# Expert weights in pieces of four adjacent rows, tokens transposed by every fourth column

## The chip, the core and the metric

The kernel runs on one core of a Trainium2 chip. The metric is the device time of one execution in microseconds (us). Work is spread over TensorE (PE; its weight loads are listed apart as PEld), VectorE (DVE), ScalarE (ACT), GpSimd (POOL), SyncE (SP) and 16 DMA engines that move data between the chip's main memory and the on-chip memory of 128 partitions. All data is 32-bit floating point but for small helpers.

## The reference

One step of a decoder layer for 256 prompt tokens and 64 sample tokens (320 together, 1024 wide): a projection, a convolution branch and a gated delta-rule branch, their merge, and then a mixture of experts in which each token takes 4 of 32 experts. The change touches the experts and the router ahead of them:

```python
logits = (h @ router_w).astype(jnp.float32) + router_b.astype(jnp.float32)
top_logit, top_idx = lax.top_k(logits, TOP_K)
gate = jax.nn.softmax(top_logit, axis=-1)
...
def expert_block(args):
    xe, e = args
    gu = xe @ w_gate_up[e] + b_gate_up[e]      # 1024 x 2048 per expert
    gt, up = jnp.split(gu, 2, axis=-1)
    gt = jnp.minimum(gt, SWIGLU_LIMIT)
    up = jnp.clip(up, -SWIGLU_LIMIT, SWIGLU_LIMIT)
    act = (up + 1.0) * (gt * jax.nn.sigmoid(SWIGLU_ALPHA * gt))
    return act @ w_down[e] + b_down[e]         # 1024 x 1024 per expert
...
return jnp.einsum('nk,nkd->nd', gate.astype(y.dtype), y)
```

Each expert has 8 MB of w_gate_up and 4 MB of w_down; all 32 together are 384 MB, and each is read once.

## The kernel before

The front part (projection, convolution, delta rule, merge, router) fills the first 440 us. Then a loop over the 32 experts runs, two experts per turn of the loop (p = 0 and 1), with an instruction stream of its own on each engine and counting semaphores between them.

For an expert, TensorE does this in order (lines 1115 to 1159). `up` (line 1052) multiplies up to 64 tokens by w_gate_up in 64 matmuls of 512 columns, two of them side by side in the array; the sum over 1024 input features runs in 8 steps k of 128 features, each with the features of one step on the 128 partitions. `gather` (line 1026) picks the tokens of the next expert with a 0/1 matrix; their 1024 features come out as two halves c of 512 columns. ScalarE copies them to `xt`. `turn_x` (line 1034) transposes them in four pieces of 128 columns, so that features lie on partitions; VectorE multiplies by the norm's weights `g2` on the way out. VectorE and ScalarE meanwhile make the activation `actb`; four transposes (line 1131) turn it in the same way. `down` (line 1066) multiplies it by w_down in 32 matmuls. In a transpose here the data is the operand that is loaded into the array as weights, and an identity matrix is streamed past it. Every second expert, `combine` (line 1073) adds the weighted results to the tokens. If more than 64 tokens chose an expert, an additional block of 32 slots goes through the same weights (`late_up`, `late_down`).

Feature f of a token stands in step k = f // 128 on partition f % 128. Weights, transposed tokens, `g2` (parameter g2, laid out by `chunks` on the host) and the router's weights `rw` all keep this layout; `turn_h2` (line 955) transposes all tokens for the router with it, and `route` (line 961) multiplies.

The weights are loaded from SP's queue, in transfers of 2 MB: four per w_gate_up (`load_gu`, line 354), two per w_down (`load_dn`, line 359). There are two buffers for w_gate_up and one for w_down. `refill` (lines 386 to 409) sets their order: when a quarter of `up` of expert e is done, the same quarter of expert e + 2 is issued; when `down` of expert e is done, w_down of expert e + 1 is issued. SP's queue is served in this order, so a w_down load stands behind the quarters issued ahead of it. `up` waits for each quarter, `down` for each half.

## Time and profile before

| | |
|---|---|
| median of 3 runs (lowest, highest) | 1472.78 us (1467.16, 1473.17) |
| span of the profiled execution | 1469.6 us |
| mean granted clock of TensorE | 0.954 |
| busy: PE / PEld / DVE / ACT / POOL | 92% / 42% / 33% / 15% / 4% |
| chain of waits: PE / DMA / DVE | 72% / 21% / 3% |
| of it, DMA of w_down | 19% |
| moved by DMA | 445.24 MB, 303 GB/s over the span |

The span runs from the first to the last instruction of one execution; the profiled execution's own time is this span, and the timed runs lie from 2.4 us below it to 3.6 us above. The chain of waits is followed back from the last instruction: at each step to what released it. A share in it is no promise: of a transfer's share only that part is lost in which the engine behind it stood still.

### The profile page before, as it was taken

Reading aid. Unit: us, or ns where it says so; the run is one execution under the profiler, and the core shown is the slowest. Engines: PE = TensorE matmul, PEld = TensorE weight load, DVE = VectorE, ACT = ScalarE, POOL = GpSimd, SP = SyncE. Lnnn points to the kernel's source line nnn. Section 1 sums busy time; section 2 is a strip of 40 time slices with the busy share of each in tenths; the row PEclk is TensorE's granted clock in tenths of the full one; section 3 lists DMA queues with packets and bytes.
Section 4 is the critical chain, followed back from the end, with each engine's and each line's share of the span. In section 5 each row is a group of like instructions: output and inputs, shape, how many; then the busy total and the mean of one; then the engine's idle time right before and its main releaser. Section 6 shows DMA issues by size and latency. Waiting matters only on the chain.

```text
span 1469.6 us, 17321 instructions
## 1 busy us (share of the span) xinstructions
PE 1355.2 (92%) x6202; PEld 621.0 (42%) x6203; DVE 487.8 (33%) x1237; ACT 216.7 (15%) x364; POOL 51.8 (4%) x50
## 2 busy tenths in 40 slices
PE   6997998998979999999999999999899998999895
PEld 4775766896443333333333333333333333333331
DVE  2597636333554123222322132132122221221223
ACT  2111152210021101111110111111101111010102
POOL 5302001000000000000000000000000000000000
PEclk9999998987978999999999999999999999999898
DMA  9748312013469899999987999999999999999731
GB/s 228 184 137 89 100 58 58 1 58 130 175 256 421 358 416 417 419 418 417 417 345 291 418 418 418 418 416 418 420 418 416 418 418 418 417 417 418 293 128 36
DMA packets 83066, 445.24 MB, mean 303 GB/s; under 512 B 6400, under 2 KB 7312, under 8 KB 50048
## 3 DMA queue, kind: packets, MB, share of 16 engines
q1 hardware_dynamic: 79600, 435.64, 75.7%
q0 software_dynamic: 2720, 7.13, 1.9%
q10 hardware_dynamic: 720, 2.12, 0.6%
q8 instruction: 18, 0.29, 0.1%
q14 instruction: 8, 0.07, 0.0%
HBM read 440.47 MB, written 4.39 MB: 303 GB/s over the span
## 4 chain that ended last, share of the span: by engine, by line
PE 72%; DMA 21%; DVE 3%; issue 1%; ACT 1%; SPq 0%; ACTq 0%; DVEq 0%
PE ps L1052 20%; DMA arena<-in_w_down 19%; PE ps L1066 15%; PE ps L710 10%; PE ps L1026 5%; PE ps L1073 4%; PE ps L927 2%; DMA arena<-in_w_main 2%; PE ps L920 1%; PE ps L814 1%; PE ps L749 1%; PE ps L694 1%; PE ps L847 1%; PE ps L838 1%; PE ps L1034 1%
## 5 line engine op out<-in xcount | busy, mean ns | idle before, releaser
L1052 PE MATMUL ps<-arena 128*64 128x512 f32 (+1 forms) x2176 | 463.8, 600 | 0.0
L1066 PE MATMUL ps<-arena 128*64 128x512 f32 (+1 forms) x1088 | 255.5, 622 | 32.6 <-DMA arena<-in_w_down 21.1
L1052 PEld LDWEIGHTS ps<-arena 128*64 128x64 f32 (+1 forms) x2176 | 153.9, 137 | 290.9 <-issue 285.6
L1537 DVE TENSOR_SCALAR arena<-ps 128x512 f32<-128x512 f32 (+1 forms) x34 | 23.5, 692 | 645.4 <-PE ps L1052 645.4
L710 PE MATMUL ps<-arena 128*128 128x320 f32 x576 | 159.1, 439 | 15.1 <-DMA arena<-in_w_main 9.5
L1066 PEld LDWEIGHTS ps<-arena 128*64 128x64 f32 (+1 forms) x1088 | 77.4, 141 | 194.8 <-issue 161.0
L710 PEld LDWEIGHTS ps<-arena 128*128 128x128 f32 x576 | 110.9, 193 | 63.0 <-issue 18.2
L1026 PE MATMUL ps<-arena 128*64 128x512 f32 (+3 forms) x420 | 104.4, 615 | 6.7 <-DVE arena L1514 6.7
L1552 DVE TENSOR_TENSOR arena<-arena,ps 128x512 f32<-128x512 f32 (+1 forms) x114 | 73.0, 681 | 59.0 <-PE ps L1073 58.4
L1073 PE MATMUL ps<-arena 128*128 128x512 f32 (+3 forms) x228 | 87.7, 610 | 5.2 <-ACT arena L633 1.4
L643 ACT ACTIVATE arena<-arena 128x512 f32<-128x512 f32 x32 | 20.2, 631 | 438.4 <-DVE arena L1537 438.4
L1026 PEld LDWEIGHTS ps<-arena 128*64 128x64 f32 (+3 forms) x420 | 26.9, 135 | 77.2 <-issue 68.5
L1225 DVE SCALAR_TENSOR_TENSOR arena<-arena 128x256 f32<-128x256 f32 x120 | 57.8, 482 | 0.0
L655 ACT ACTIVATE arena<-ps 64x512 f32<-64x512 f32 x32 | 18.9, 592 | 258.3 <-PE ps L1066 258.3
L1073 PEld LDWEIGHTS ps<-arena 128*128 128x128 f32 (+3 forms) x228 | 29.4, 170 | 51.7 <-issue 45.8
L1532 DVE TENSOR_TENSOR arena<-ps,arena 128x256 f32<-128x256 f32 (+1 forms) x70 | 25.9, 412 | 42.7 <-PE ps L1034 30.8
L1228 DVE SCALAR_TENSOR_TENSOR arena<-arena 128x64 f32<-128x64 f32 x120 | 33.7, 281 | 0.0
L648 ACT ACTIVATE arena<-ps 128x512 f32<-128x512 f32 x32 | 19.2, 599 | 88.1 <-PE ps L1131 62.4
L1034 PE MATMUL ps<-arena 128*128 128x128 f32 x132 | 21.2, 284 | 11.2 <-ACT arena L646 11.2
L1520 DVE TENSOR_SCALAR arena<-arena 128x64 f32<-128x64 f32 (+3 forms) x108 | 30.4, 310 | 0.6
L1034 PEld LDWEIGHTS ps<-arena 128*128 128x128 f32 x132 | 15.4, 143 | 35.3 <-ACT arena L646 25.3
L927 PE MATMUL ps<-arena 128*128 128x512 f32 x64 | 28.5, 598 | 1.3 <-DVE arena L1387 1.3
(286 smaller groups left out, 1006.3 us busy)
## 6 DMA issues: line engine op xcount, KB each, us to landing
arena<-in_w_gate_up SPq DMA_DIRECT2D x128, 2048.0 KB, 24.5
arena<-in_w_down SPq DMA_DIRECT2D x64, 2048.0 KB, 20.7
arena<-in_w_main SPq DMA_DIRECT2D x40, 512.0 KB, 4.0
arena<-in_w_merge_out SPq DMA_DIRECT2D x1, 3072.0 KB, 10.2
arena<-in_w_conv_out POOLq DMA_DIRECT2D x1, 2048.0 KB, 15.5
arena<-in_w_delta_out SPq DMA_DIRECT2D x1, 2048.0 KB, 8.4
out_delta_s<-arena POOLq DMA_DIRECT2D x1, 2048.0 KB, 19.6
arena<-in_xT SPq DMA_DIRECT2D x1, 1280.0 KB, 6.9
```

What stands on the lines that cost most here:

```text
L710: i = pe.matmul(ps[:, j, 0:N], wring[:, j, k], hT[:, k], start=(k == 0), stop=(k == KD - 1))
L927: i = pe.matmul(ps[0:P, 2 * t + c, :], mixed[:, k, tok(t)], wm[k][:, c * 512:(c + 1) * 512], start=(k == 0), stop=(k == KD - 1))
L1026: m = pe.matmul(ps[slots * c:slots * (c + 1), 3, :], pk[rows(t), t, 0:slots], h2_of(t)[:, c * 512:(c + 1) * 512], start=(t == 0), stop=(t ...
L1034: return pe.transpose(out, rows_in, ident)
L1052: m = pe.matmul(outs[q], tokens[:, k % 4, k // 4], w[:, k, q * 512:(q + 1) * 512], start=False, stop=(k == KD - 1))
L1066: m = pe.matmul(ps[slots * c:slots * (c + 1), 2, :], actT[:, k % 4, a:a + slots], dn[:, k, c * 512:(c + 1) * 512], start=(k == 0), stop=(k ...
L1073: m = pe.matmul(combined(t, c), g(c)[:, tok(t)], y(c), start=True, stop=True)
L1225: stt(out=cacc[:, j, 0:NP], in0=cext[:, j, bass.ds(w, NP)], scalar=dw_w[:, j, bass.ds(w, 1)], in1=cacc[:, j, 0:NP], op0=ALU.mult, op1=ALU. ...
L1228: stt(out=seqs(cacc[:, j]), in0=cext_s[:, j, :, bass.ds(w, TS)], scalar=dw_w[:, j, bass.ds(w, 1)], in1=seqs(cacc[:, j]), op0=ALU.mult, op1 ...
L1520: ts(out(t), iot(rows(t)), pos[rows(t), t, bass.ds(e, 1)], gates[rows(t), t, bass.ds(e, 1)], ALU.is_equal, ALU.mult)
L1532: i = tt(out[:, :, c], src[:, :, c], over(g[:, :, c].unsqueeze(2), P, 4, slots), ALU.mult)
L1552: tt(part, part, combined(t, c), ALU.add).then_inc(done, 1)
```

## The change

In a half of 512 rows, feature f now stands on partition f // 4, in step f % 4: partition p holds the four adjacent rows 4p to 4p + 3 of each half of a weight matrix. A transfer of w_gate_up takes two adjacent rows of 8 KB per partition, one of w_down four adjacent rows of 4 KB: 16 KB in one piece per partition either way. The tokens follow: step j of a half is made by a transpose of every fourth column from j on (`spread`), for the gathered tokens, the activation, the late blocks and the router's tokens. `g2` is laid out to match on the host, and the router's weights are loaded in two transfers, one per half, so that the count on their semaphore is 128 instead of 112. Sizes, order and count of the expert transfers stay.

```diff
+        def spread(a, k):
+
+            return a[:, (k // 4) * 512:(k // 4 + 1) * 512].rearrange("r (p j) -> r p j", j=4)[:, :, k % 4]
...
-            sp.dma_start(rw, router_w.rearrange("(k p) n -> p k n", p=P)).then_inc(sem("ld_rw"), 16)
+            for c in range(2):
+                sp.dma_start(rw[:, 4 * c:4 * c + 4], router_w[c * 512:(c + 1) * 512].rearrange(
+                    "(p j) n -> p j n", j=4)).then_inc(sem("ld_rw"), 16)
...
             def load_gu(e, p, parts=range(KD // 2)):
                 for r in parts:
-                    sp.dma_start(gu[p][:, 2 * r:2 * r + 2], w_gate_up[bass.ds(e, 1), 2 * r * P:2 * (r + 1) * P, :]
-                                 .rearrange("o (k p) n -> p (o k) n", p=P)).then_inc(sem(f"ld_gu{p}_{r}"), 16)
+                    c, j = r // 2, 2 * (r % 2)
+                    rows_of_half = w_gate_up[bass.ds(e, 1), c * 512:(c + 1) * 512, :].rearrange("o (p j) n -> p (o j) n", j=4)
+                    sp.dma_start(gu[p][:, 2 * r:2 * r + 2], rows_of_half[:, j:j + 2]).then_inc(sem(f"ld_gu{p}_{r}"), 16)
 
             def load_dn(e):
                 for r in range(2):
-                    sp.dma_start(dn[:, 4 * r:4 * r + 4], w_down[bass.ds(e, 1), 4 * r * P:4 * (r + 1) * P, :]
-                                 .rearrange("o (k p) n -> p (o k) n", p=P)).then_inc(sem(f"ld_dn{r}"), 16)
+                    sp.dma_start(dn[:, 4 * r:4 * r + 4], w_down[bass.ds(e, 1), r * 512:(r + 1) * 512, :]
+                                 .rearrange("o (p j) n -> p (o j) n", j=4)).then_inc(sem(f"ld_dn{r}"), 16)
...
-                    i = pe.transpose(out, h2_of(t)[:, k * P:(k + 1) * P], ident[rows(t), rows(t)])
+                    i = pe.transpose(out, spread(h2_of(t), k), ident[rows(t), rows(t)])
...
-                    m = turn(ps[:, 3, j * 2 * slots:(j + 1) * 2 * slots], xt[0:2 * slots, j * P:(j + 1) * P])
+                    m = turn(ps[:, 3, j * 2 * slots:(j + 1) * 2 * slots], spread(xt[0:2 * slots], j))
...
-                        m = pe.transpose(ps[:, 0, j * P:(j + 1) * P], actb[:, j * P:(j + 1) * P], ident)
+                        m = pe.transpose(ps[:, 0, j * P:(j + 1) * P], spread(actb, j), ident)
...
-    par = {"g1": chunks(i["norm1_g"][0]), "g2": chunks(i["norm2_g"][0]),
+    par = {"g1": chunks(i["norm1_g"][0]), "g2": i["norm2_g"][0].reshape(2, P, 4).transpose(1, 0, 2).reshape(P, KD),
```

SP's issues between the front part and the loop, before (the last numbers are the transfer's shape, partitions first; neighbouring dimensions that are contiguous on both sides are joined):

```order
L342 DMA arena<-in_router_w 128x8x32
L346 DMA arena<-in_consts 128x128 x2
L346 DMA arena<-in_consts 128x8
L346 DMA arena<-in_consts 128x33
L347 DMA arena<-in_params 128x32
L349 DMA arena<-in_b_down 32x1024
L354 DMA arena<-in_w_gate_up 128x2x2048 x3
L359 DMA arena<-in_w_down 128x4x1024 x2
L354 DMA arena<-in_w_gate_up 128x2x2048 x5
```

And the same place after:

```order
L347 DMA arena<-in_router_w 128x128 x2
L352 DMA arena<-in_consts 128x128 x2
L352 DMA arena<-in_consts 128x8
L352 DMA arena<-in_consts 128x33
L353 DMA arena<-in_params 128x32
L355 DMA arena<-in_b_down 32x1024
L362 DMA arena<-in_w_gate_up 128x4096 x3
L366 DMA arena<-in_w_down 128x4096 x2
L362 DMA arena<-in_w_gate_up 128x4096 x5
```

One more issue stands here for router_w, and both kinds of expert transfers have one run of 4096 elements per partition. Nothing else moves, and the loop's transfers stand in the same order with the same shapes as these; TensorE, VectorE, ScalarE and GpSimd have the same instructions in the same order.

## Rows read from the trace of the kernel before

**Rows 1.** The page's slices: 40 equal parts of the span, busy tenths, GB/s.
```profile
PE   6997998998979999999999999999899998999895
...
DMA  9748312013469899999987999999999999999731
GB/s 228 184 137 89 100 58 58 1 58 130 175 256 421 358 416 417 419 418 417 417 345 291 418 418 418 418 416 418 420 418 416 418 418 418 417 417 418 293 128 36
```

**Rows 2.** Chain of waits in order of time: start us, us, what.
```profile
450.72 15.44 PE ps L1052 x64
...
481.71 13.73 PE ps L1052 x64
...
742.15 13.73 PE ps L1052 x64
...
802.01 13.73 PE ps L1052 x64
...
829.30 13.73 PE ps L1052 x64
...
885.87 13.73 PE ps L1052 x64
...
1029.68 25.30 DMA arena<-in_w_down
...
1059.80 25.30 DMA arena<-in_w_down
...
1360.32 13.73 PE ps L1052 x64
```

**Rows 3.** Stretches: length, busy us of PE, PEld, DVE, ACT, POOL, PEclk, DMA share, GB/s.
```profile
802.00:1000.00 198.00, 190.83 (x895) 69.32 (x892) 48.60 (x115) 26.44 (x43) 0.00 (x0) 1.00 1.02 418
1000.00:1350.00 350.00, 327.98 (x1490) 114.21 (x1486) 83.24 (x190) 44.48 (x70) 0.00 (x0) 0.98 1.02 418
```

**Rows 4.** Line 359 (w_down): who waited for it, us, times.
```profile
  PEld ps L1066: 33.1, 21
```

**Rows 5.** DMA from 1046 to 1054 us, then from 1055.1 to 1059.7 us.
```profile
DMA packets 824, 3.31 MB, mean 414 GB/s; under 512 B 27, under 2 KB 27, under 8 KB 812
...
DMA packets 255, 1.96 MB, mean 426 GB/s; under 512 B 16, under 2 KB 16, under 8 KB 16
```

**Rows 6.** Instructions in order of time: start, us, engine, line, operation, idle before.
```profile
1049.91 3.65 PE L1066 MATMUL ps<-arena 128*64 128x512 f32 x16 [2.25 <-DMA arena<-in_w_down]
...
1055.03 3.65 PE L1066 MATMUL ps<-arena 128*64 128x512 f32 x16 [1.46 <-DMA arena<-in_w_down]
```

**Rows 7.** DMA queue of SP from 0 to 3 us (xT): packets, MB, share.
```profile
q1 hardware_dynamic: 22, 0.23, 32.6%
```

**Rows 8.** Single lines: duration ns min/median/max, first and last start, forms.
```profile
L1131 PEld LDWEIGHTS ps<-arena x128: 139/141/143, 472.7 to 1440.8; 128*128 128x128 f32 x128
...
L1135 PEld LDWEIGHTS ps<-arena x48: 136/139/143, 499.7 to 1441.3; 128*128 128x128 f32 x32, 64*128 64x128 f32 x16
L1135 PE MATMUL ps<-arena x48: 272/273/273, 499.8 to 1441.3; 128*128 128x128 f32 x32, 64*128 64x64 f32 x16
...
L694 PEld LDWEIGHTS ps<-arena x72: 182/189/334, 221.8 to 348.6; 128*128 128x128 f32 x48, 64*128 64x128 f32 x24
...
L866 PEld LDWEIGHTS ps<-arena x64: 186/192/333, 313.4 to 323.0; 128*128 128x128 f32 x64
```

**Rows 9.** Instructions in order of time, two places.
```profile
406.36 1.87 PE L961 MATMUL ps<-arena 128*128 128x32 f32 x16
...
876.12 0.47 PEld L1131 LDWEIGHTS ps<-arena 128*128 128x128 f32 x4
```

**Rows 10.** The router's weights (line 342, DMA) and their first use (line 961).
```profile
L342 SPq DMA_DIRECT2D arena<-in_router_w x1: 469/469/469, 340.5 to 340.5; - x1
...
DMA to landing us min/median/max: 12.6/12.6/12.6
...
L961 PEld LDWEIGHTS ps<-arena x48: 183/227/333, 405.9 to 426.8; 128*128 128x128 f32 x32, 128*64 128x64 f32 x16
```

More of the change, by code:

```diff
@@ L974, in _ @@
             merge(1, 1)
-            pe.wait_ge(sem("ld_rw"), 112)
+            pe.wait_ge(sem("ld_rw"), 128)
             pe.wait_ge(sem("x2_done"), 2)
@@ L1090, in late_down @@
                 for j in range(4):
-                    turn(heads(1, P, 2 * LATE)[:, j], actb[0:2 * LATE, j * P:(j + 1) * P])
+                    turn(heads(1, P, 2 * LATE)[:, j], spread(actb[0:2 * LATE], j))
                 for t in range(NT):
@@ L1570, in _ @@
             place(0, first, SLOTS, sem("p_ready"))
-            dve.wait_ge(sem("ld_rw"), 112)
+            dve.wait_ge(sem("ld_rw"), 128)
             select(0, 0)
```

## The prediction

> **What bounds the kernel now.** I read the slices of the page first [rows 1]. From the thirteenth slice to the last but one, the matrix engine is at least 80% busy, and the transfer engines carry 416 to 421 GB/s with few breaks: both are near full, and which one ends last has to be read stage by stage. The chain of waits gives the two paces [rows 2]. Where no transfer is late, the first matmul of one expert and that of the expert two further on lie 829.30 and 885.87 us into the span: 56.57 us a pair, 28.285 us an expert. From about 1000 us the chain jumps between loads of w_down and the last 16 matmuls of line 1066, and the load at 1029.68 has its successor at 1059.80: 30.12 us an expert. That is the transfers' pace: the stretch from 1000 to 1350 us moves 418 GB/s at a share of 1.02, and so does the stretch before it, in which the matrix engine does not wait [rows 3]. So the transfers lose 30.12 - 28.285 = 1.835 us per expert against the engine, and prefetched weights hide that until the lead is used up. The only tile of weights that the engine is seen to wait for is w_down, 33.1 us over 21 waits on the side of the weight loads [rows 4].
>
> Two stages can be summed this way [rows 2]. Stage A, experts 1 to 9, runs from 481.71 to 742.15: 260.44 us, against 9 x 28.285 = 254.6, so 5.9 us of waiting; the lead absorbed the other 9 x 1.835 - 5.9 = 10.6. An expert with an additional block, between 742 and 802 us, lets the transfers catch up. Stage B, experts 11 to 29, runs from 802.01 to 1360.32: 558.31 against 537.4, so 20.9 us of waiting and a lead of 34.9 - 20.9 = 14.0. Then another such expert hides the last loads. Expert 0 also took 15.44 instead of 13.73 us for its first product. All that faster loads can give is therefore about 5.9 + 20.9 + 1.7 = 28.5 us.
>
> **Part 1: longer pieces.** The bytes stay, the number of pieces falls. Now w_gate_up comes in 8 KB pieces and w_down in 4 KB ones: 8 us in a w_down stretch show 812 of 824 packets under 8 KB, a stretch of w_gate_up 16 of 255 [rows 5]. Their prices: the two halves of one w_down landed at about 1049.91 and 1055.03, where the waiting matmuls begin [rows 6]. 2 MB in 512 pieces, 32 on each of 16 engines, took 5.12 us: 160 ns a piece. The rest of the 30.12 us, 30.12 - 2 x 5.12 = 19.88 us, carried the 64 pieces of w_gate_up per engine: 310.6 ns each. Two pieces of 4 KB cost 320, so a piece costs 2 x 160 - 310.6 = 9.4 ns whatever its length, and 150.6 ns per 4 KB. A 16 KB piece then costs 9.4 + 4 x 150.6 = 612 ns. An expert needs 48 of them per engine instead of 128: 48 x 612 = 29.37 us, 0.75 less than now. Pieces above 8 KB are not cut up in this trace: of the 10 KB pieces of xT, 22 packets carry 0.23 MB [rows 7].
> The Trainium skill, page "DMA: Bandwidth & Descriptors", section "Why small descriptors are slow (HBM only)", speaks for less: a fixed cost of about three cycles per packet plus 32 bytes of metadata. With the page's 850 MHz that is, as an estimate, some 4.7 ns instead of 9.4, and the gain per expert would be 0.38 us. The measured stretches decide for 9.4.
>
> With 29.37 the transfers lose 1.085 us per expert. Stage A: 9 x 1.085 = 9.8, under its lead of 10.6, no waiting left: -5.9. Stage B: 19 x 1.085 - 14.0 = 6.6 instead of 20.9: -14.3. Before expert 0 two w_down and seven w_gate_up loads of 2 MB share the queue; each is now 8 x 612 = 4.90 us, so they end 2 x 0.22 + 7 x 0.07 = 0.9 earlier: -0.9 out of the 1.71. Sum: -21.1 us. What is late next is again w_down, in the last six experts of stage B; after that the matrix engine itself.
>
> **Part 2: transposes read every fourth column.** The operand that changes is the one loaded as weights: where 64 rows of 128 columns are turned, the load is 64x128 and the matmul streams 64 columns [rows 8]. Each expert has 8 such turns, four of line 1034 and four of line 1131, all in the engine's own order between the first and the second product, so anything they lose is on the engine's path. They are short: four loads of line 1131 take 0.47 us together, that is 0.14 + 3 x 0.11 [rows 9]; the loads set a pace of 110 ns for 128 columns. Outside the loop there are 24 turns of h2 (line 955) and four of the first gather: 8 x 32 + 28 = 284 in all, without the additional blocks. No row shows a weight load whose columns lie 16 bytes apart. From below it costs nothing: line 694 loads one column 128 times over, the other departure from neighbouring columns in this trace, and needs 182 to 189 ns like the ordinary loads of line 866 with 186 to 192 [rows 8]. A gain is excluded, because no column comes sooner than its neighbour does now. From above, if each of the 128 columns cost what four neighbours cost together, a load takes 4 x 110: +330 ns. I take 0, by the nearest row: a column already takes 110 / 128 = 0.86 ns, two periods of the 2.4 GHz clock that rows 3 grant, and line 961 shows the same pace when the streamed side is only 32 columns (16 in 1.87 us, 117 ns) [rows 9].
> The Trainium skill, page "Advanced Engine Details and Errata", section "SBUF Cachelines", speaks against this part: lines are 16 bytes, and "Need at least two hits on a cacheline to absorb SRAM access latency". Four-byte columns at a step of 16 bytes hit each line once. The page gives no price, and no run here shows one; it is the second rival below.
>
> **Part 3: small things.** router_w is two transfers with 512-byte pieces instead of one with 128-byte pieces: one more issue of about 0.47 us on SP, at 340.5, ahead of the constants; they land some 12.6 us later, around 353, and are wanted at 405.9 [rows 10]: cost 0, under more than 50 us of cover. Order and waits of all engines stay. VectorE and ScalarE read the same tiles in the same shapes.
>
> Sum on the profiled execution: 1469.6 - 21.1 = 1448.5 us. Its span is 3.2 us under the median of 1472.8 and inside the runs shown, so I carry the difference over: **1452 us**.
>
> **Rivals.**
> 1. The longer piece saves only what 8 KB saves already: 16 KB cost 2 x 310.6. For it: no weight piece over 8 KB is in the trace; against it: the 10 KB packets. Then an expert is 96 x 310.6 = 29.82; stage A waits 9 x 1.535 - 10.6 = 3.2, stage B 15.2; gain 2.7 + 5.7 + 0.4 = 9 us: 1464.
> 2. The spread columns cost something, up to double: +x ns per turn. From x = 44 on, the engine loses so much that no wait for weights is left, and the change is 284x - 27.7 us (5.9 + 20.9 + 0.9): 1457 at 44 ns, 1465 at 72, 1473 at 98, 1476 at 110. By the quoted rule a load would leave 110 ns; the time is this rival's.
> 3. The slower side: the turn is bound by its reads, each column paying close to a line of its own. Place: the eight turns between the products; from x = 124 ns on it is slower by over 0.5%, and at the upper bound 284 x 0.33 - 27.7 = +66: 1539. For it: nothing else runs on TensorE there. Against it: the two clock periods that a column has anyway.
> 4. Pieces 16 KB long at a pitch of 32 KB read worse. At the 4 KB row's price per byte, 640 ns each, an expert takes 30.72, stage A waits 5.4 and stage B 11.4 more, the start 1: +18, 1491. Nothing in the profile speaks for it beyond the pitch being untried.
>
> **How the numbers follow.** Forecast (full rate gain, x under 44 ns): 0.52, with its own range of 1445 to 1460: down to the whole 28 us of waiting, up to x = 44. Rival 1: 0.13; rival 2 (44 to 124 ns): 0.16; rival 3: 0.12; rival 4: 0.07. What can be told from no change is 0.5%, 7.4 us. Faster: 0.52, with 0.05 of rival 1 and 0.05 of rival 2: 0.62. Slower: 0.12 + 0.07, and 0.02 for rivals 1 and 2 together: 0.21. Same: 0.17. The range 1444 to 1484 leaves out most of rivals 3 and 4.
>
> **What would show it.** A right part 1: w_down and w_gate_up both in 16 KB packets at about 428 GB/s in stage B, w_down loads in the chain 29.4 us apart, first waits for them only in the last third of stage B, and some 10 us of waiting on the weight-load side instead of 33.1. A right part 2: loads of the eight turns still 139 to 143 ns [rows 8], and pairs of experts in stage A 56.6 us apart. Wrong: pairs longer than 57 us with no wait for weights in them (rivals 2 and 3), or w_down loads still 30 us apart (rivals 1 and 4).

## The result, and the profile after

The changed kernel took 1464.55 us (median of 5 runs, 1461.29 to 1464.91), the kernel before 1472.78: a ratio of 0.9945, with a 95% interval of 0.9922 to 0.9967. Three later measurements beside the kernel before, on two chips, gave 0.9926 (0.9911 to 0.9942), 0.994 (0.9918 to 0.9963) and 0.9938 (0.9917 to 0.9959). So the change gives 8 to 11 us. The direction was right. The time lies in the wide range of 1444 to 1484 us that also held the rivals, but above the 1445 to 1460 of the forecast itself: of its 21 us some 40 to 50% came.

Lines of the changed kernel stand 7 lower down: `up` is L1059, `down` L1073, `turn_x` L1041, the late blocks' turns L1042, the turns of the activation L1138. Its page, the slices of PE, DMA and GB/s, and the chain by engine:

```profile
PE   6997998998989999999999999999999999999895
...
DMA  9748312013449899999994999999999999999631
GB/s 224 187 139 87 104 58 58 1 58 131 176 178 417 355 429 429 427 429 428 429 384 190 418 429 429 428 428 429 428 429 429 428 429 427 429 428 429 274 129 36
DMA packets 41355, 445.25 MB, mean 304 GB/s; under 512 B 5392, under 2 KB 6560, under 8 KB 16528
...
PE 90%; DMA 3%; DVE 3%; ACT 2%; issue 1%; ACTq 0%; DVEq 0%; SPq 0%
```

Where 416 to 421 GB/s stood [rows 1] there are 427 to 429, and DMA's share of the chain fell from 21% to 3%. Of 41355 packets, 41355 - 16528 = 24827 have 8 KB or more; 384 MB in pieces of 16 KB are 24576, so the pieces are not cut up. The line of w_down loads says who still waits for them, beside 33.1 us over 21 waits before [rows 4] (line, us, times):

```profile
  PEld ps L1073: 2.2, 2
```

This profile shows the least of five of the changed kernel: in the other four these waits are 5.4 to 11.4 us and DMA's share of the chain 4 to 7%.

The chain in order of time (start us, us, what), to be laid beside [rows 2]:

```profile
488.20 13.73 PE ps L1059 x64
...
744.37 13.73 PE ps L1059 x64
...
808.83 13.74 PE ps L1059 x64
836.26 13.73 PE ps L1059 x64
...
893.05 13.73 PE ps L1059 x64
...
1325.21 23.00 DMA arena<-in_w_down
1352.34 13.73 PE ps L1059 x64
```

A pair of experts in which nothing is late lasts 893.05 - 836.26 = 56.79 us instead of 56.57. Stage B (808.83 to 1352.34) is 543.5 us instead of 558.3, stage A (488.20 to 744.37) 256.2 instead of 260.4: both shorter. But stage A starts 6.5 us later, and the expert with an additional block between the stages takes 64.5 us (744.37 to 808.83) instead of 59.9. The loads of the turns (duration ns min/median/max, first and last start, forms):

```profile
L1138 PEld LDWEIGHTS ps<-arena x128: 209/212/213, 479.1 to 1432.2; 128*128 128x128 f32 x128
...
L1042 PEld LDWEIGHTS ps<-arena x32: 304/327/328, 773.8 to 1400.4; 64*128 64x128 f32 x32
```

139/141/143 became 209/212/213 for the first [rows 8]. L1042 is the turn of the late blocks, which is an ordinary matmul by the identity; before, this line read:

```profile
L1035 PEld LDWEIGHTS ps<-arena x32: 183/188/335, 770.2 to 1409.2; 64*128 64x128 f32 x32
```

A table of stages, in us, from the start of one `up` to that of another, as means over the profiles of one kernel (taken on several chips; "loads only" is the kernel of the first experiment):

| stage | before, 2 profiles | changed, 5 profiles | loads only, 2 profiles |
|---|---|---|---|
| to the second expert | 481.9 | 486.0 | 484.7 |
| A, experts 1 to 9 | 260.6 | 256.7 | 258.4 |
| experts 10 and 30 (late blocks) | 59.8 + 61.2 | 63.9 + 63.3 | 61.7 + 60.9 |
| B | 558.2 | 544.3 | 544.8 |
| last expert and end | 46.7 | 47.6 | 47.2 |
| span | 1468.4 | 1461.8 | 1457.7 |

### The profile page after: what moved, and what is told of

It is laid out like the page before. It is cut to its first block, busy times and chain, and to the rows that moved or that the text cites. A ratio compares the mean times of both kernels' runs of the same rounds, so it can differ in the third digit from the quotient of the medians.

```text
span 1462.7 us, 17322 instructions
## 1 busy us (share of the span) xinstructions
PE 1362.8 (93%) x6202; PEld 636.7 (44%) x6203; DVE 488.4 (33%) x1237; ACT 216.6 (15%) x364; POOL 51.8 (4%) x50
## 2 busy tenths in 40 slices
DMA packets 41355, 445.25 MB, mean 304 GB/s; under 512 B 5392, under 2 KB 6560, under 8 KB 16528
## 4 chain that ended last, share of the span: by engine, by line
PE 90%; DMA 3%; DVE 3%; ACT 2%; issue 1%; ACTq 0%; DVEq 0%; SPq 0%
PE ps L1059 30%; PE ps L1073 17%; PE ps L717 10%; PE ps L1033 7%; PE ps L1080 6%; PE ps L934 2%; DMA arena<-in_w_down 2%; DMA arena<-in_w_main 1%; PE ps L756 1%; PE ps L927 1%; PE ps L821 1%; PE ps L1041 1%; PE ps L1054 1%; PE ps L701 1%; PE ps L1138 1%
## 5 line engine op out<-in xcount | busy, mean ns | idle before, releaser
L1059 PE MATMUL ps<-arena 128*64 128x512 f32 (+1 forms) x2176 | 465.3, 602 | 0.0
L1059 PEld LDWEIGHTS ps<-arena 128*64 128x64 f32 (+1 forms) x2176 | 155.1, 137 | 291.2 <-issue 285.9
L1073 PE MATMUL ps<-arena 128*64 128x512 f32 (+1 forms) x1088 | 248.2, 609 | 19.2 <-ACT arena L657 17.5
L1073 PEld LDWEIGHTS ps<-arena 128*64 128x64 f32 (+1 forms) x1088 | 77.5, 139 | 174.1 <-issue 171.2
L717 PEld LDWEIGHTS ps<-arena 128*128 128x128 f32 x576 | 111.5, 194 | 61.4 <-issue 17.0
L1041 PEld LDWEIGHTS ps<-arena 128*128 128x128 f32 x132 | 19.9, 207 | 34.3 <-ACT arena L653 25.3
L1041 PE MATMUL ps<-arena 128*128 128x128 f32 x132 | 23.2, 300 | 11.2 <-ACT arena L653 11.2
```

The lines of the kernel that those rows point to most:

```text
L717: i = pe.matmul(ps[:, j, 0:N], wring[:, j, k], hT[:, k], start=(k == 0), stop=(k == KD - 1))
L1041: return pe.transpose(out, rows_in, ident)
L1059: m = pe.matmul(outs[q], tokens[:, k % 4, k // 4], w[:, k, q * 512:(q + 1) * 512], start=False, stop=(k == KD - 1))
L1073: m = pe.matmul(ps[slots * c:slots * (c + 1), 2, :], actT[:, k % 4, a:a + slots], dn[:, k, c * 512:(c + 1) * 512], start=(k == 0), stop=(k ...
```

## The experiments

**1 and 2. Loads without turns, turns without loads.** First, the changed kernel with the three kinds of turns behind the router in contiguous columns:

```diff
-                    m = turn(ps[:, 3, j * 2 * slots:(j + 1) * 2 * slots], spread(xt[0:2 * slots], j))
+                    m = turn(ps[:, 3, j * 2 * slots:(j + 1) * 2 * slots], xt[0:2 * slots, j * P:(j + 1) * P])
...
-                    turn(heads(1, P, 2 * LATE)[:, j], spread(actb[0:2 * LATE], j))
+                    turn(heads(1, P, 2 * LATE)[:, j], actb[0:2 * LATE, j * P:(j + 1) * P])
...
-                        m = pe.transpose(ps[:, 0, j * P:(j + 1) * P], spread(actb, j), ident)
+                        m = pe.transpose(ps[:, 0, j * P:(j + 1) * P], actb[:, j * P:(j + 1) * P], ident)
```

> The changed kernel with neighbouring columns again in the loop's turns (gathered tokens, activation, late blocks); the loads stay in 16 KB pieces and the router keeps its spread turns. So the features of a token no longer meet their own weights in the experts; the routing is unchanged. Clock theory: what the forecast missed is time at half the granted clock that fell in other places (front part, the expert with an additional block, odd experts), and the spread turns cost only the 9 to 12 ns each by which the pace of their loads rose, about 0.1 us per expert. Then this kernel is about 3 us under the changed one: ratio to the kernel before 0.990 to 0.995, pairs of experts 56.57 us apart instead of 56.79. Turn theory: the spread turns cost the missing 12 us. Then it is 1452 us, ratio 0.985 to 0.988.

Measured: 1457.28 us against 1471.32, ratio 0.9909 (0.988 to 0.9937): 14 us less, 9 to 18 by the interval. The chain of its last experts in stage B:

```profile
1141.08 24.60 DMA arena<-in_w_down
1169.81 13.73 PE ps L1059 x64
1199.82 24.60 DMA arena<-in_w_down
1228.55 13.74 PE ps L1059 x64
1258.59 24.61 DMA arena<-in_w_down
```

Two experts lie 1228.55 - 1169.81 = 58.74 us apart: 29.37 each, the transfers' pace that the prediction had worked out, against 30.12 before [rows 2]. Second, the changed kernel with the old loads:

```diff
-                    c, j = r // 2, 2 * (r % 2)
-                    rows_of_half = w_gate_up[bass.ds(e, 1), c * 512:(c + 1) * 512, :].rearrange("o (p j) n -> p (o j) n", j=4)
-                    sp.dma_start(gu[p][:, 2 * r:2 * r + 2], rows_of_half[:, j:j + 2]).then_inc(sem(f"ld_gu{p}_{r}"), 16)
+                    sp.dma_start(gu[p][:, 2 * r:2 * r + 2], w_gate_up[bass.ds(e, 1), 2 * r * P:2 * (r + 1) * P, :]
+                                 .rearrange("o (k p) n -> p (o k) n", p=P)).then_inc(sem(f"ld_gu{p}_{r}"), 16)
...
```

(w_down likewise.)

> The changed kernel with the expert loads of before (8 KB and 4 KB pieces); all turns stay spread. So the features of a token do not meet their own weights in the experts; the routing is unchanged. Clock theory: 0.1 us per expert, of which the stage that waits for weights hides its part: +1 to +4 us over the kernel before, ratio 1.000 to 1.003, w_down loads in the chain still 30.1 us apart. Turn theory: +8 to +14 us, ratio 1.005 to 1.010.

Measured: 1479.55 us, ratio 1.0055 (1.0037 to 1.0073): 8 us more, as the turn theory had it, while the first experiment's ratio lies in the range of the clock theory: neither holds alone. The turns cost something and the loads give about 14, not 21.

**3. Fill the gaps of the odd experts.** In the changed kernel's odd experts the second product sometimes takes 8.7 us instead of 7.1. Three matmuls without use were put where PE stands idle in odd experts.

```diff
+                    if p:
+                        pe.wait_ge(sem("y_ready"), e + 1)
+                        fill(1)
                     turn_x(SLOTS, sem("xt_ready"), sem("xg_mm"), e + 2)
...
+                    if p:
+                        fill(2)
```

> The changed kernel, with three more matmuls of 128x512 in each odd expert, in TensorE's waits for ScalarE: one ahead of the turn of the gathered tokens, two between the last turn and the second product. They write into the bank of the second product, which clears it afterwards, so nothing else changes. Clock theory: the second product of some odd experts ran 1.5 to 1.7 us long (8.56 to 8.78 instead of 7.09 us, four times in the profile of the changed kernel) with the granted clock at half; with the gaps filled these go away: -4 to -7 us against the changed kernel, about 1458, and the mean granted clock rises by about 0.01. Theory of idle cover: the added matmuls lengthen each odd expert, since the two after the turns take 0.86 us of a gap of 1.09 and the one before them 0.43 of 0.7; the stretches at half clock come anyway, and the time is 1465 to 1470.

Measured: 1472.73 us, ratio 1.0012 (0.999 to 1.0033): the gain is gone, and the time lies above both expectations. The place in question, first in the changed kernel (instructions; then stretches: length, busy us of PE, PEld, DVE, ACT, POOL, granted clock, DMA share, GB/s):

```profile
621.69 8.67 PE L1073 MATMUL ps<-arena 128*64 128x512 f32 x32 [1.09 <-ACT arena L657]
```

```profile
621.70:626.00 4.30, 4.30 (x14) 1.40 (x16) 0.62 (x4) 0.00 (x0) 0.00 (x0) 0.63 1.01 431
626.00:630.40 4.40, 4.40 (x24) 1.43 (x22) 0.00 (x0) 0.00 (x0) 0.00 (x0) 1.00 1.00 425
```

PE stood idle for 1.09 us, and for 0.70 us shortly before that; then most of the first 4.3 us ran at 1.2 GHz (a granted clock of 0.63 as the mean of the two levels). That costs some 1.6 us, and no load is waited for. With the gaps filled, the stretch of stage B has the full clock:

```profile
810.00:1340.00 530.00, 528.70 (x2399) 190.72 (x2397) 130.42 (x298) 68.48 (x108) 0.00 (x0) 1.00 1.01 427
```

So in this profile the falls are gone with the gaps. One profile alone would not show it, since a kernel with open gaps can have none either (ninth experiment); but the mean granted clock of the ten runs is 0.959, against 0.956 over the 26 runs of the changed kernel. Where the clock did not fall, an odd expert became 0.83 us longer (28.25 instead of 27.42): some 13 us over 16 of them, more than the falls had cost.

**4. Three steps between the columns.** The changed kernel with the router's tokens turned by every eighth column and the activation by every second (the features then don't meet their weights; other tokens go to other experts, so its time of 1405.64 us compares with nothing).

```diff
-                    i = pe.transpose(out, spread(h2_of(t), k), ident[rows(t), rows(t)])
+                    i = pe.transpose(out, by_eight(h2_of(t), k), ident[rows(t), rows(t)])
...
-                        m = pe.transpose(ps[:, 0, j * P:(j + 1) * P], spread(actb, j), ident)
+                        m = pe.transpose(ps[:, 0, j * P:(j + 1) * P], by_two(actb, j), ident)
```

> The changed kernel with other steps in two of the turns: the router's tokens by every eighth column, the activation by every second, the gathered tokens by every fourth as before. Routing and experts no longer meet their own weights, so only the durations of the weight loads are read, not the time. Neighbouring columns took 139 to 143 ns per load of 128, every fourth 209 to 213. Line theory (lines of 16 bytes, at least two hits per line): every second column 139 to 145, every eighth 207 to 215 like every fourth. Distance theory (the cost grows with the step): every second about 165, every eighth 240 or more.

Measured, for steps of 4, 2 and 8 columns in this order:

```profile
L1047 PEld LDWEIGHTS ps<-arena x132: 195/210/231, 451.5 to 1374.3; 128*128 128x128 f32 x132
```
```profile
L1144 PEld LDWEIGHTS ps<-arena x128: 205/208/213, 478.3 to 1374.8; 128*128 128x128 f32 x128
```
```profile
L968 PEld LDWEIGHTS ps<-arena x24: 182/193/207, 401.6 to 428.9; 128*128 128x128 f32 x16, 64*128 64x128 f32 x8
```

Steps of 2, 4 and 8 give medians of 208, 210 and 193 ns; neighbouring columns 141 [rows 8]. The first step away from neighbouring columns costs, and a longer one not more. (A step of 8 was measured on the router's tokens, where neighbouring columns take 141 ns too and a step of 4 takes 212.) The rule of the prediction's second part (the Trainium skill, page "Advanced Engine Details and Errata", section "SBUF Cachelines") makes a step of 2, which has two columns in a line of 16 bytes, cheaper than a step of 4; the measurement doesn't agree.

**5 to 7. The same kernels again.** The changed kernel with a timed series, then both kernels once more for their traces; no edit.

> The changed kernel as it is, timed beside the kernel before on one chip, for the sizes that the parts must add up to, and profiled a second time to see whether its front part (ahead of the expert loop, the same instructions in both kernels up to the router) is late in each execution or was so once. In the first profiles the first product of the second expert began at 481.71 us before and at 488.20 after, at 480.82 with loads alone and at 486.72 with turns alone. Chance theory: the stretches at half the granted clock fall differently from run to run, so this start lies anywhere between 480 and 490 in either kernel. Systematic theory: 486 or later in every profile of a kernel with spread turns in the loop, 482 or earlier without. Ratio to the kernel before 0.993 to 0.996 by either.

> A third profile of the changed kernel, for the same question. Chance theory: first product of the second expert anywhere from 480 to 490 us. Systematic theory: 486 or later.

> A second profile of the kernel before, for the same question. Chance theory: first product of the second expert anywhere from 480 to 490 us. Systematic theory: 482 or earlier.

Measured: 1465.64 us against 1476.65 (the ratio 0.9926 above), and single runs of 1464.45 (changed) and 1468.92 (before). They fill the table of stages: A and B are shorter and expert 10 is longer in every profile of the changed kernel. The second expert began at 485.3 and 484.6 us in the two new profiles of the changed kernel and at 482.2 in that of the kernel before. So the systematic theory, 486 or later, is out; the 4 us between the means are taken up below.

**8. Only w_down in long pieces.** The kernel before with the new load of w_down and only the activation turned by every fourth column:

```diff
-                    sp.dma_start(dn[:, 4 * r:4 * r + 4], w_down[bass.ds(e, 1), 4 * r * P:4 * (r + 1) * P, :]
-                                 .rearrange("o (k p) n -> p (o k) n", p=P)).then_inc(sem(f"ld_dn{r}"), 16)
+                    sp.dma_start(dn[:, 4 * r:4 * r + 4], w_down[bass.ds(e, 1), r * 512:(r + 1) * 512, :]
+                                 .rearrange("o (p j) n -> p (o j) n", j=4)).then_inc(sem(f"ld_dn{r}"), 16)
...
-                        m = pe.transpose(ps[:, 0, j * P:(j + 1) * P], actb[:, j * P:(j + 1) * P], ident)
+                        m = pe.transpose(ps[:, 0, j * P:(j + 1) * P], spread(actb, j), ident)
```

> Only w_down in 16 KB pieces, and only the activation's four turns per expert spread; w_gate_up, the gathered tokens, the router and the norm's weights as before. Price theory (a fixed 9.4 ns per piece): an expert's transfers take 64 x 310.6 + 16 x 612 ns = 29.67 us instead of 30.12, w_down loads in the chain of the last stage 29.6 to 29.8 apart; that is about half of the gain of the loads alone (14 us measured with loads only), less half of the cost of the turns: -3 to -7 us, ratio 0.995 to 0.998. Rival: the gain is w_gate_up's (pieces of 8 KB), w_down's shorter transfer is hidden: distance 30.1, ratio 1.000 to 1.003.

Measured: 1473.42 us against 1476.65, ratio 0.9974 (0.9954 to 0.9994). The chain:

```profile
1271.22 24.83 DMA arena<-in_w_down
1300.84 24.88 DMA arena<-in_w_down
```

29.62 us an expert, where the price theory had 29.67 and its rival 30.1: the price per piece holds for w_down alone too, and both tensors share in the gain.

**9 and 10. Undo the late turns, undo the loop's turns.** Each is the changed kernel with one of the two kinds of turns in contiguous columns again. In the first:

```diff
+                    rows_in = xt[0:2 * slots, j * P:(j + 1) * P] if slots == LATE else spread(xt[0:2 * slots], j)
...
-                    turn(heads(1, P, 2 * LATE)[:, j], spread(actb[0:2 * LATE], j))
+                    turn(heads(1, P, 2 * LATE)[:, j], actb[0:2 * LATE, j * P:(j + 1) * P])
```

> The changed kernel, but the 16 turns of the late blocks (two groups of four in each of the two experts that have a late block) again take contiguous columns of the gathered tokens and of the activation; the late tokens' features then don't meet the rows of their weights. Theory (the late turns, ordinary matmuls by a 64-row identity, are the dear ones): four of them took 1.94 us in the changed kernel's trace and 0.96 us in that of before, so 4 groups x 0.98 = 3.9 us less than the changed kernel of this call, a ratio of about 0.990 to the kernel before; experts 10 and 30 about 2 us shorter each, everything else as in the changed kernel. Rival (the whole loss lies in the loop's 256 turns of 128 columns): the same time as the changed kernel within 1 us.

In the second:

```diff
+                    rows_in = spread(xt[0:2 * slots], j) if slots == LATE else xt[0:2 * slots, j * P:(j + 1) * P]
...
-                        m = pe.transpose(ps[:, 0, j * P:(j + 1) * P], spread(actb, j), ident)
+                        m = pe.transpose(ps[:, 0, j * P:(j + 1) * P], actb[:, j * P:(j + 1) * P], ident)
```

> The changed kernel, but the 256 turns of the loop (four of the tokens and four of the activation in each expert, and the first gather) again take contiguous columns, while the late blocks' 16 and the router's 24 stay spread; the loop's features then don't meet the rows of their weights. Theory (256 turns at 14 ns more each, from 56.79 against 56.57 us for a pair of experts that PE bounds): 3.5 us less than the changed kernel of this call; where the transfers bound the expert it is 29.4 us as before, so no gain there. Experts 10 and 30 still carry the late turns. Rival (the late turns hold the whole of the 7 us): within 1 us of the changed kernel.

Measured beside the changed kernel (1466.41 us, ratio 0.994): without the late turns 1463.99, ratio 0.9911 (0.9888 to 0.9934), so 2.4 us less by the medians and 4.3 by the ratios; without the loop's 1466.0, ratio 0.9932 (0.991 to 0.9954), 0.4 or 1.2 us less. The late turns in the changed kernel's trace, and with them undone (start, us; eight matmuls are four turns):

```profile
793.40 2.08 PE L1042 MATMUL ps<-arena 64*128 64x64 f32 x8
```

```profile
796.63 1.10 PE L1042 MATMUL ps<-arena 64*128 64x64 f32 x8
```

0.98 us for four turns, and there are four such groups: 3.9 us. The run agrees with this, but its interval overlaps with that of the changed kernel, so the run alone doesn't show it. The stretches of experts 10 and 30 do, first of the kernel before, then of the changed one (columns as in the third experiment):

```profile
742.15:802.01 59.86, 54.03 (x278) 17.73 (x275) 16.47 (x35) 7.62 (x13) 0.00 (x0) 0.97 0.73 296
1360.32:1422.93 62.61, 56.75 (x277) 18.78 (x275) 16.50 (x35) 7.61 (x13) 0.00 (x0) 0.92 0.46 185
```

```profile
744.37:808.83 64.46, 58.68 (x277) 20.53 (x275) 16.48 (x35) 7.59 (x13) 0.00 (x0) 0.92 0.64 268
1352.34:1414.18 61.84, 56.05 (x277) 19.99 (x275) 16.47 (x35) 7.60 (x13) 0.00 (x0) 0.97 0.45 188
```

At a granted clock of 0.97 the changed kernel takes 61.84 - 59.86 = 1.98 us more, at 0.92 64.46 - 62.61 = 1.85: two groups of 0.98 each. The loop's turns should have given 3.5 us. The medians give 0.4 and the ratios 1.2, with intervals that overlap, so this run can't tell 3.5 from nothing. The chain of the tenth experiment:

```profile
985.66 13.73 PE ps L1060 x64
1012.95 13.73 PE ps L1060 x64
1042.23 13.73 PE ps L1060 x64
1071.22 13.73 PE ps L1060 x64
1100.50 13.73 PE ps L1060 x64
```

Odd experts of 27.29 us (985.66 to 1012.95) and of 28.99 (1042.23 to 1071.22, with a fall of the clock as in the third experiment), even ones of 29.28 between them: this trace has such falls in 5 of the 10 odd experts of stage B, the changed kernel's first trace in 3. Stage B is 544.4 us here, 545.1 with the late turns undone, 544.8 without any of these turns and 544.3 in the changed kernel. That is what the transfers need, 19 x 29.37 less the prediction's lead of 14.0: 544.0. Here PE spends the time at the low clock and waits for no load in stage B. Where the clock hardly falls, it waits instead. These are its waits for w_down in stage B, first of the first experiment's kernel (contiguous turns), then with the late turns alone undone (spread turns in the loop; us, times, longest). The first has one fall in the odd experts of stage B, the second none.

```profile
PE ps L1073 <- DMA arena<-in_w_down: 10.6, 7, 1.7
```

```profile
PE ps L1074 <- DMA arena<-in_w_down: 9.0, 7, 1.6
```

In these two profiles stage B lasts 545.5 and 545.1 us: the some 2 us that PE wins by contiguous turns (19 x 0.11) come back as 1.6 us more of waiting. Only stage A, 9 experts, can show 0.11 us per expert: 1.0 us. My expectation had counted all 32.

**11. The order made by the writes.** No turn takes every fourth column; instead VectorE writes the second norm's result and the clamped activation in the order of the weights.

```diff
-                ts(h2_of(t), xs[0:n, t], stat_y[0:n, col], None, ALU.mult).then_inc(sem("h2_ready"), 1)
+                ts(h2_of(t).rearrange("r (c j p) -> r c p j", c=2, j=4), xs[0:n, t].rearrange("r (c p j) -> r c p j", c=2, j=4),
+                   stat_y[0:n, col], None, ALU.mult).then_inc(sem("h2_ready"), 1)
...
-                ts(tmp[0:n], gate, LIMIT, None, ALU.min).then_inc(clamped, 1)
+                ts(by_step(tmp[0:n]), in_fours(gate), LIMIT, None, ALU.min).then_inc(clamped, 1)
...
-                ts(actb[0:n], upper, -LIMIT, LIMIT, ALU.max, ALU.min).then_inc(chain, 1)
+                ts(by_step(actb[0:n]), in_fours(upper), -LIMIT, LIMIT, ALU.max, ALU.min).then_inc(chain, 1)
```

> Weights and router table as in the changed kernel, in pieces of 16 KB, but no turn takes every fourth column: the second norm's last multiplication writes each half of its 1024 features in the order that the weights want (all that are 0 modulo 4, then 1, 2, 3), and the two clamps of the expert's activation read gate and up half every fourth column and write in that order, so that all turns take contiguous columns. Theory (the turns cost 7 us, the writes nothing, since the second norm's 3 multiplications and the 2 clamps per block keep their element counts): the loads' whole gain, about 14 us less than the kernel before, ratio 0.988 to 0.993, and about 7 us less than the changed kernel of this call. Rival (VectorE pays for the step too): two clamps of 512 elements per block at up to double their time lengthen the chain from up to the turn of the activation by some 0.5 to 1 us per expert where PE has nothing else, 34 blocks, so up to 30 us slower than the theory's time.

Measured: 1469.32 us, ratio 0.9958 (0.9938 to 0.9978), where the changed kernel beside it had 1466.41 and 0.994. The intervals overlap, but 7 us less than the changed kernel is excluded. The rival was right that VectorE pays. The clamp of the gate, here and in the changed kernel:

```profile
L1549 DVE TENSOR_SCALAR arena<-ps x34: 1050/1058/1068, 467.5 to 1431.2; 128x512 f32<-128x512 f32 x32, 64x512 f32<-64x512 f32 x2
```

```profile
L1544 DVE TENSOR_SCALAR arena<-ps x34: 683/692/693, 472.6 to 1428.0; 128x512 f32<-128x512 f32 x32, 64x512 f32<-64x512 f32 x2
```

As built, the clamps read in order and step on the write; a step on the read was not tried. The two lost some 0.36 us each. Odd experts, where PE has little else, took 27.79 us, against 27.28 in the kernels with contiguous turns; even ones stayed at 29.28, covered by `combine`.

**12. The changed kernel beside 9 to 11.** No edit.

> The changed kernel itself, for comparison on the same chip: ratio 0.9926 to 0.9945 to the kernel before, as it measured until now.

Measured: 1466.41 us against 1476.9, ratio 0.994 (0.9918 to 0.9963), as expected.

**13 to 15. The tokens by the write, and the split on one chip.** The first keeps from the eleventh experiment only the norm's write, which happens three times in all, and leaves the activation's loop turns spread; three of the four late turns of the activation become transposes.

```diff
-                m = turn(ps[:, 3, j * 2 * slots:(j + 1) * 2 * slots], spread(xt[0:2 * slots], j))
+                m = turn(ps[:, 3, j * 2 * slots:(j + 1) * 2 * slots], xt[0:2 * slots, j * P:(j + 1) * P])
...
                 for j in range(4):
-                    turn(heads(1, P, 2 * LATE)[:, j], spread(actb[0:2 * LATE], j))
+                    if j:
+                        pe.transpose(heads(1, P, 2 * LATE)[:, j], spread(actb[0:2 * LATE], j), ident[0:2 * LATE, 0:2 * LATE])
+                    else:
+                        turn(heads(1, P, 2 * LATE)[:, j], spread(actb[0:2 * LATE], j))
...
-                ts(h2_of(t), xs[0:n, t], stat_y[0:n, col], None, ALU.mult).then_inc(sem("h2_ready"), 1)
+                ts(h2_of(t).rearrange("r (c j p) -> r c p j", c=2, j=4), xs[0:n, t].rearrange("r (c p j) -> r c p j", c=2, j=4),
+                   stat_y[0:n, col], None, ALU.mult).then_inc(sem("h2_ready"), 1)
```

> The changed kernel, with two differences: the second norm's last multiplication writes each half of its features in the order that the weights want, so that the turns of the tokens (128 in the loop, 8 in the late blocks, 24 for the router) take contiguous columns; and three of the four turns of a late block's activation are transposes, not ordinary matmuls by the identity. The loop's turns of the activation stay spread. Theory: against the changed kernel 128 x 14 ns = 1.8 us less in the loop, two groups of late turns 2.0 us less, the other two groups 3/4 of 2.0 = 1.5 us less; the norm's 3 multiplications (step four on their write) cost at most 3 x 0.7 us more, and lie on the chain: about 4 us less than the changed kernel, ratio to the kernel before 0.990 to 0.992. Rival (stretches at half clock in the experts take back what the turns give, as with the loop's turns undone): within 1.5 us of the changed kernel of this call.

The second is the kernel of the first experiment, the third the changed kernel, no edit.

> The kernel of the first experiment again (long pieces, all turns after the router's in contiguous columns, so the features don't meet the rows of their weights), now beside the changed kernel on one chip. Theory (turns cost 7 us in all: 3.5 in the loop, 3.9 in the late blocks): 7 us less than the changed kernel of this call. Rival (the turns cost little, and the 14 us of the first experiment came from that chip and its stretches at half clock): within 2 us of the changed kernel.

> The changed kernel itself, for comparison on the same chip: 8 to 11 us less than the kernel before.

Measured against 1474.24 us before: tokens by the write 1458.87, ratio 0.99 (0.9874 to 0.9926); loads only 1460.66, ratio 0.9908 (0.988 to 0.9937); changed 1465.46, ratio 0.9938 (0.9917 to 0.9959). So the turns that the first experiment undoes cost the changed kernel 4.4 us by the ratios (4.8 by the medians). That is in line with 3.9 for the late turns and 1.0 for stage A, but the intervals overlap, and neither the rival's 2 nor the 7 of my theory is excluded. The version with the tokens by the write, which leaves nothing out, has the lowest ratio of all, inside the 0.990 to 0.992 of its theory; from the kernel with the loads only it can't be told apart. Its three longer multiplications lost 0.5 us each (duration ns min/median/max, with contiguous and with stepped write):

```profile
L1426 DVE TENSOR_SCALAR arena<-arena x3: 747/754/757, 397.1 to 427.1; 128x1024 f32<-128x1024 f32 x2, 64x1024 f32<-64x1024 f32 x1
```

```profile
L1429 DVE TENSOR_SCALAR arena<-arena x3: 1208/1272/1277, 392.8 to 422.7; 128x1024 f32<-128x1024 f32 x2, 64x1024 f32<-64x1024 f32 x1
```

Its late turns of the activation (loads of one ordinary turn, then of three transposes):

```profile
786.23 0.54 PEld L1042 LDWEIGHTS ps<-arena 64*128 64x128 f32 x2 [0.81 <-issue]
786.52 0.59 PEld L1099 LDWEIGHTS ps<-arena 64*128 64x128 f32 x3
```

A transpose loads once, an ordinary turn twice; four ordinary ones took 1.94 us, one and three transposes 786.52 + 0.59 - 786.23 = 0.88.

## Why the prediction was right in sign and wrong in size

- **Part 1, the price of a piece: right.** 16 KB at 612 ns gave 29.37 us an expert, and 29.37 was seen where PE waits; pieces of 16 KB are not cut up, and a pitch of 32 KB does no harm, so rivals 1 and 4 are out. The page "DMA: Bandwidth & Descriptors" of the Trainium skill (section "Why small descriptors are slow (HBM only)") would have had, as an estimate, 30.12 - 0.38 = 29.74; the measurement decides for the piece's 9.4 ns. Stage B was to give 14.3 us: it gave 13.9 (558.2 to 544.3). That the time ended at 1464.55, beside the 1464 and 1465 of rivals 1 and 2, is chance: an expert of 29.37 us is not rival 1's 29.82, and 14 ns per turn (part 2 below) is not rival 2's 72.
- **Part 1, stage A: the term of 5.9 us of "waiting" was mis-sized.** It was a difference to the pace without falls of the clock, and I put all of it down to loads. (The pace was off too: stage A has five odd experts of 27.28 us and four even ones of 29.28, 253.5 in all and not 254.6, so the difference is 6.9 us; in stage B it is 22.0 and not 20.9, which leaves the gain of 14.3 as it was.) Before, in stage A (490 to 742 us), who waited for what (us, times, longest):

```profile
PE ps L1066 <- DMA arena<-in_w_down: 2.2, 1, 2.2
```

and two of the long experts, where no load is late (the columns are those of the stretches above):

```profile
614.40:618.80 4.40, 4.19 (x12) 1.31 (x14) 0.87 (x4) 0.08 (x1) 0.00 (x0) 0.61 1.02 422
...
672.50:676.90 4.40, 4.12 (x12) 1.32 (x14) 0.86 (x4) 0.15 (x1) 0.00 (x0) 0.61 1.03 421
```

  PE at 1.2 GHz for part of the second product: some 1.6 us each, which no load gives back. The loads alone shortened stage A by 260.6 - 258.4 = 2.2 us, the one wait there was; three falls make up the rest of the 6.9. In the changed kernel it is 3.9 us, because its profiles show one or two such falls in stage A where those of the other two kernels show three. The count goes with the turns in all profiles but that with filled gaps: three or four falls in the six whose loop turns are contiguous, one or two in the ten whose turns of the activation are spread. Why is open.
- **Part 1, the start (-0.9 us): there was nothing to give back.** I had taken the 1.71 us by which expert 0's first product was longer for a wait. No wait for a load stands there; the product began at 1.2 GHz:

```profile
450.70:454.00 3.30, 3.30 (x12) 0.83 (x10) 2.88 (x6) 0.00 (x0) 0.00 (x0) 0.50 1.02 425
```

  The second expert began between 480.6 and 492.5 us in the profiles of all kernels, and the granted clock of the first 480 us between 0.90 (later) and 0.91 (earlier). The loads-only kernel alone showed 480.6 and 488.8, the changed one 484.0 to 488.3, the one before 481.5 and 482.2, but the kernel of the eighth experiment, whose front part is that of before, 490.9. Whether the change adds anything to this scatter is open.
- **Part 2, the turns at 0: the step that failed.** The nearest row was the wrong one: a load of one repeated column and the pace of a transpose in contiguous columns said nothing of a step. The price is small where the turn is a transpose: four loads took 0.57 us instead of 0.47 [rows 9].

```profile
479.13 0.57 PEld L1138 LDWEIGHTS ps<-arena 128*128 128x128 f32 x4
```

  An expert became (56.79 - 56.57) / 2 = 0.11 us longer, 14 ns for each of its eight turns, far under the 44 ns at which rival 2 was to begin. Where it is paid: 1.0 us in stage A; in stage B the transfers hide it. What I left out with the words "without the additional blocks" was dear: 16 turns of late blocks are ordinary matmuls that load twice, and each load's pace doubled (8 loads in 1.94 us instead of 0.96), 3.9 us in all. By the sum of the table the two experts with late blocks went from 121.0 to 127.2 us; the rest of the 6.2 is time at the low clock, as the stretches at equal clock in the ninth experiment show.
- **Part 3 and the order: right.** Nothing waited for router_w, and no rival of reordering arose.

Put together for the runs: stage B -13.9, stage A's one wait -2.2, its turns +1.0, the late turns +3.9 make -11.2 us, where 8.2, 11.0, 10.5 and 8.8 us less were measured. Each lies below the sum. The sum leaves out the rest of the table: 4.1 us more up to the second expert, 2.3 more in the late blocks, 0.9 more at the end and 2.7 less in stage A, where the time at the low clock scatters between executions. The turns alone beside the old loads cost 8 us (5.4 to 10.7 by the interval), of which 4.9 are explained; in that kernel's profile the second expert began 4.7 us later than the mean of before, and whether that is scatter too stays open.

## What to carry to other kernels

Before an excess over the best pace is booked as waiting for transfers, read for each long stretch whether a wait ends on a transfer or the granted clock is low: the first comes back when loads get faster, the second does not. When an operand's layout changes, count every reader of it, the rare blocks too, and each by its own kind of instruction; here 16 rare turns cost 3.9 us, and 256 common ones 1.0 where it could be seen. If a new order of the data must be made, make it once ahead of the loop, in a write whose length is paid three times, not 34.

## What was not expected of the hardware

- A load whose columns lie 2, 4 or 8 apart takes 193 to 210 ns where neighbouring columns take 141; yet four in a row for transposes need only 0.57 us instead of 0.47, since they overlap. In the late turns, whose identity product loads each 64x128 block twice, eight went from 0.96 to 1.94 us.
- VectorE pays for a step on its write too: 692 ns became 1058 for 512 columns read from the matmuls' results, 754 became 1272 for 1024 columns within the on-chip memory.
- Falls to 1.2 GHz behind the gaps of the odd experts come and go between executions of one kernel, each worth some 1.6 us: of the 10 odd experts of stage B, the profiles with long pieces show them in none to five, with contiguous turns and with spread ones. With the gaps filled there is none, in one profile.
